# Squares behind each update of x, norms and LayerNorm steps at other places in the order of a fused decoder layer

## The diff under test

Five things in the list of steps and in the programs that follow it:

- `sq` is now a step for one chunk. At the end of each FFN and in the output projection the square of a chunk follows the update of that chunk by one step (B's output projection by two), where before all eight squares of a half stood together, later in the list. Each `norm` and `h` that reads those squares moves up in the list too: for A behind B's first down projections, for the first tile's B and for H likewise earlier, for the second norm of FFN2's A behind the first output projection of B.
- The squares for the next tile's A stand among FFN2's second half of up projections, one chunk after each; its `norm` and `h` too, where before they stood among FFN2's down projections.
- In the first FFN of tiles 1 to 3 the first half of the up projections goes over A and B in blocks of 8 and 3 columns of the FFN, where before it was all 11 for A and then all 11 for B. B's squares, norm and `h` stand 2 to 3 steps earlier.
- A's LayerNorm step `ln` stands ahead of p(B,2) and p(B,3), and B's `st` and `ln` ahead of all eight of A's `wo`. A one-element Ln in front of each `ln` on ScalarE has the function's table loaded ahead of the wait for the statistics.
- At the start GpSimd waits for all eight chunks of B's x, not four, before it asks for the rest of the first weights.

```diff
@@ -62,17 +62,32 @@
 
     out = []
 
-    def ffn(j, f, subs, ups, downs):
-
-        if f == 0:
-            blocks = GROUPS if j == 0 else ((0, FCH),)
+    def sq(j, n, s, c0, c1):
+        for c in range(c0, c1):
+            out.append(("sq", j, n, s, c))
+
+    def ffn(j, f, subs, hooks):
+
+        if f == 0 and j == 0:
+            blocks = GROUPS
         else:
             blocks = ((0, 8), (8, 3))
+
+        def up(s, fc):
+            out.append(("up", j, f, s, fc))
+            behind(("up", s, fc))
+
+        def behind(key):
+            for st in hooks.get(key, ()):
+                if st[0] == "sq":
+                    sq(*st[1:])
+                else:
+                    out.append(st)
+
         for c0, nf in blocks:
             for s in subs:
                 for fc in range(c0, c0 + nf):
-                    out.append(("up", j, f, s, fc))
-                    out.extend(ups.get((s, fc), ()))
+                    up(s, fc)
         for dg in range(2):
             for s in subs:
                 for dl in range(4):
@@ -80,26 +95,38 @@
         for g0, nf in GROUPS:
             for s in subs:
                 for fi in range(nf):
-                    out.append(("up", j, f, s, FCH + g0 + fi))
+                    up(s, FCH + g0 + fi)
         for s in subs:
             for dc in range(KC):
                 out.append(("down", j, f, s, 1, dc))
-                out.extend(downs.get((s, dc), ()))
+
+                if dc > 0:
+                    sq(j, 1 if f == 0 else 3, s, dc - 1, dc)
+                behind(("down", s, dc))
+            sq(j, 1 if f == 0 else 3, s, KC - 1, KC)
 
     for j in range(nt):
         subs = (A, B, H) if j == 0 else (A, B)
-        downs = {(B, 0): [("sq", j, 1, A)], (B, 3): [("norm", j, 1, A)], (B, 4): [("h", j, 1, A)]}
+        hooks = {("down", B, 0): [("norm", j, 1, A)], ("down", B, 1): [("h", j, 1, A)]}
         if j == 0:
             for s in subs:
                 out.append(("load", 0, s))
-            for kind in ("sq", "norm", "h"):
-                out.append((kind, 0, 0, A))
-            ups = {(A, 3): [("sq", 0, 0, B), ("norm", 0, 0, B), ("h", 0, 0, B)],
-                   (B, 3): [("sq", 0, 0, H), ("norm", 0, 0, H), ("h", 0, 0, H)]}
+            sq(0, 0, A, 0, KC)
+            out.append(("norm", 0, 0, A))
+            out.append(("h", 0, 0, A))
+            hooks[("up", A, 3)] = [("sq", 0, 0, B, 0, KC), ("norm", 0, 0, B), ("h", 0, 0, B)]
+            hooks[("up", B, 0)] = [("sq", 0, 0, H, 0, KC)]
+            hooks[("up", B, 2)] = [("norm", 0, 0, H)]
+            hooks[("up", B, 3)] = [("h", 0, 0, H)]
+            hooks[("down", H, 0)] = [("norm", 0, 1, B)]
+            hooks[("down", H, 1)] = [("h", 0, 1, B)]
         else:
-            ups = {(A, 0): [("sq", j - 1, 3, B)], (A, 2): [("norm", j - 1, 3, B)], (A, 3): [("out", j - 1, B)],
-                   (A, 6): [("sq", j, 0, B)], (A, 8): [("norm", j, 0, B)], (A, 9): [("h", j, 0, B)]}
-        ffn(j, 0, subs, ups, downs)
+            hooks[("up", A, 0)] = [("norm", j - 1, 3, B)]
+            hooks[("up", A, 1)] = [("out", j - 1, B)]
+            hooks[("up", A, 4)] = [("sq", j, 0, B, 0, 4)]
+            hooks[("up", A, 5)] = [("sq", j, 0, B, 4, KC)]
+            hooks[("up", A, 6)] = [("norm", j, 0, B), ("h", j, 0, B)]
+        ffn(j, 0, subs, hooks)
 
         def ag(s, c):
             out.append(("ag", j, s, c))
@@ -107,32 +134,22 @@
         def p(s, c):
             out.append(("p", j, s, c))
 
-        def halo():
+        last = H if j == 0 else B
+        ag(A, 0)
+        ag(A, 1)
+        out.append(("norm", j, 1, last))
+        ag(A, 2)
+        out.append(("h", j, 1, last))
+        ag(A, 3)
+        out.append(("rl", j, A))
+        for c in range(CC):
+            p(A, c)
+        if j == 0:
             for c in range(CC):
                 ag(H, c)
             out.append(("rl", j, H))
             for c in range(CC):
                 p(H, c)
-
-        ag(A, 0)
-        out.append(("sq", j, 1, B))
-        ag(A, 1)
-        ag(A, 2)
-        ag(A, 3)
-        out.append(("norm", j, 1, B))
-        out.append(("rl", j, A))
-        p(A, 0)
-        out.append(("h", j, 1, B))
-        if j == 0:
-            out.append(("sq", j, 1, H))
-        p(A, 1)
-        p(A, 2)
-        if j == 0:
-            out.append(("norm", j, 1, H))
-            out.append(("h", j, 1, H))
-        p(A, 3)
-        if j == 0:
-            halo()
         out.append(("tree", j, A))
         for c in range(CC):
             ag(B, c)
@@ -152,9 +169,9 @@
         out.append(("st", j, A, 2))
         p(B, 1)
         out.append(("st", j, A, 3))
+        out.append(("ln", j, A))
         p(B, 2)
         p(B, 3)
-        out.append(("ln", j, A))
         out.append(("tree", j, B))
         if j == 0:
             for half in range(2):
@@ -168,34 +185,39 @@
         out.append(("yr", j, A))
         for dc in range(4):
             out.append(("wq", j, A, dc))
-        for dc in range(4):
-            out.append(("st", j, B, dc))
+        for c in range(CC):
+            out.append(("st", j, B, c))
+        out.append(("ln", j, B))
+        for dc in range(KC):
             out.append(("wo", j, A, dc))
-        out.append(("ln", j, B))
-        for dc in range(4, KC):
-            out.append(("wo", j, A, dc))
+            if dc > 0:
+                sq(j, 2, A, dc - 1, dc)
+        sq(j, 2, A, KC - 1, KC)
         out.append(("yr", j, B))
         for dc in range(KC):
             out.append(("wq", j, B, dc))
-        out.append(("sq", j, 2, A))
         for dc in range(KC):
             out.append(("wo", j, B, dc))
-            if dc == 4:
+            if dc == 0:
                 out.append(("norm", j, 2, A))
-            if dc == 5:
+            if dc == 1:
                 out.append(("h", j, 2, A))
+            if dc > 1:
+                sq(j, 2, B, dc - 2, dc - 1)
+        sq(j, 2, B, KC - 2, KC)
         if j + 1 < nt:
             out.append(("load", j + 1, A))
 
-        ups = {(A, 0): [("sq", j, 2, B)], (A, 2): [("norm", j, 2, B)], (A, 3): [("h", j, 2, B)]}
-        downs = {(B, 0): [("sq", j, 3, A)], (B, 3): [("norm", j, 3, A)], (B, 4): [("out", j, A)]}
+        hooks = {("up", A, 1): [("norm", j, 2, B)], ("up", A, 2): [("h", j, 2, B)],
+                 ("down", B, 0): [("norm", j, 3, A)], ("down", B, 1): [("out", j, A)]}
         if j + 1 < nt:
-            downs[(A, 0)] = [("sq", j + 1, 0, A)]
-            downs[(A, 3)] = [("norm", j + 1, 0, A)]
-            downs[(A, 4)] = [("h", j + 1, 0, A)]
-            downs[(B, 4)].append(("load", j + 1, B))
-        ffn(j, 1, (A, B), ups, downs)
-    out.append(("sq", nt - 1, 3, B))
+
+            for c in range(KC):
+                hooks[("up", A if c < 4 else B, FCH + c % 4)] = [("sq", j + 1, 0, A, c, c + 1)]
+            hooks[("up", A, FCH + 5)] = [("norm", j + 1, 0, A)]
+            hooks[("up", A, 2 * FCH - 1)] = [("h", j + 1, 0, A)]
+            hooks[("down", B, 1)].append(("load", j + 1, B))
+        ffn(j, 1, (A, B), hooks)
     out.append(("norm", nt - 1, 3, B))
     out.append(("out", nt - 1, B))
     return out
@@ -628,15 +650,13 @@
         for st in steps:
             kind, j = st[0], st[1]
             if kind == "sq":
-                _, _, nn, s = st
-                n, i = SUB_N[s], NORM[st[1:]]
-                for c in range(KC):
-                    q = KC * i + c
-                    need.wait_ge(*x_done(j, nn, s, c))
-                    if q >= NSQ:
-                        need.wait_ge(nsq_added, sq_sums(*divmod(q - NSQ, KC)))
-                    a.activation(out=sqf[q % NSQ][:, 0:n], in_=x_of(j, s)[:, c, :],
-                                 func=AF.Square).then_inc(nsq_done, 1)
+                _, _, nn, s, c = st
+                n, i = SUB_N[s], NORM[st[1:4]]
+                q = KC * i + c
+                need.wait_ge(*x_done(j, nn, s, c))
+                if q >= NSQ:
+                    need.wait_ge(nsq_added, sq_sums(*divmod(q - NSQ, KC)))
+                a.activation(out=sqf[q % NSQ][:, 0:n], in_=x_of(j, s)[:, c, :], func=AF.Square).then_inc(nsq_done, 1)
             elif kind == "norm":
                 n, i = SUB_N[st[3]], NORM[st[1:]]
                 need.wait_ge(*full_of(st))
@@ -701,6 +721,8 @@
             elif kind == "ln":
                 s = st[2]
                 e = half_no(j, s)
+
+                a.activation(out=scrap[:], in_=epsc[:, 0:1], func=AF.Ln)
                 need.wait_ge(*free_of(("st", j, s)))
                 a.activation(out=lnV, in_=lnV, func=AF.Ln, bias=epsc[:, 1:2]).then_inc(lnr_done, 1)
                 need.wait_ge(lnr_done, 2 * e + 1)
@@ -748,18 +770,19 @@
         for st in steps:
             kind, j = st[0], st[1]
             if kind == "sq":
-                _, _, nn, s = st
-                n, i = SUB_N[s], NORM[st[1:]]
-
-                for c in range(1, KC):
-                    need.wait_ge(nsq_done, KC * i + c + 1)
-                    if sq_sums(i, c) > 1:
```

(21 more changed lines are left out.)

## The program it belongs to

```python
D_MODEL, BATCH, SEQ, D_FF = 1024, 4, 8192, 2816
D_CONV, D_POOL, CONV_WIDTH, POOL_WINDOWS = 512, 512, 31, (2, 4, 8, 16)

def _swiglu(h, w_gate, w_up, w_down):
    return (jax.nn.silu(h @ w_gate) * (h @ w_up)) @ w_down

def reference(x, ...):
    x = x + 0.5 * _swiglu(_rmsnorm(x, ffn1_norm), ffn1_w_gate, ffn1_w_up, ffn1_w_down)
    h = _rmsnorm(x, mix_norm)
    proj = h @ w_in
    a, g, p = proj[..., :512], proj[..., 512:1024], proj[..., 1024:]
    u = a * jax.nn.sigmoid(g)
    u = _causal_depthwise_conv(u, conv_dw, conv_dw_b)
    u = jax.nn.silu(_layernorm(u, conv_ln_g, conv_ln_b))
    conv_out = u @ conv_pw
    pool_out = _multiscale_pool(p, pool_w, pool_scale)   # trailing means over 2, 4, 8, 16 positions minus the token
    x = x + jnp.concatenate([conv_out, pool_out], axis=-1) @ w_out
    x = x + 0.5 * _swiglu(_rmsnorm(x, ffn2_norm), ffn2_w_gate, ffn2_w_up, ffn2_w_down)
    return _rmsnorm(x, final_norm)
```

## The kernel as it stood

| | |
|---|---|
| time, median of 3 runs (lowest to highest) | 2444.2 us (2442.65 to 2444.31) |
| profiled execution: its time; span of its slowest core (core 2) | 2443.95 us; 2442.4 us |
| busy: PE, DVE, ACT, POOL | 2272.9, 903.5, 630.9, 400.4 us |
| chain that ended last, by engine | PE 81%, DMA 7%, SyncE's queue 3%, DVE 3%, ACT 3%, issue 2% |
| most of that chain | FFN up (L519) 46%, FFN down (L532) 25% |

### Its profile

The page is one execution under the profiler, slowest core; times in us unless marked ns, Lnnn a source line. Parts: engine busy times, 40 slices in busy tenths (PEclk is TensorE's granted clock), DMA queues, the critical chain, the costliest instruction groups (busy, mean ns, idle before and its releaser), DMA issues.

```text
span 2442.4 us, 32817 instructions; the slowest of 8 cores (2425.1 to 2442.4 us)
## 1 busy us (share of the span) xinstructions
PE 2272.9 (93%) x11706; PEld 1062.1 (43%) x11706; DVE 903.5 (37%) x1402; ACT 630.9 (26%) x1083; POOL 400.4 (16%) x420
## 2 busy tenths in 40 slices
PE   4999987999979999699998999889998999979997
PEld 1444443444434446244443444534443444534443
DVE  4222444422542244532273225452246223453225
ACT  3201244301330115420142013441124111443012
POOL 1420053000001006300000001800000100440000
PEclk8999998999989999899999999999999999989998
DMA  9338445474657354536374735435537553352631
GB/s 174 45 41 107 59 68 111 80 97 57 94 123 115 52 94 75 106 49 95 49 150 82 109 57 103 71 70 82 84 59 164 86 81 59 87 94 43 95 55 70
DMA packets 215630, 206.87 MB, mean 85 GB/s; under 512 B 37552, under 2 KB 197808, under 8 KB 214448
## 3 DMA queue, kind: packets, MB, share of 16 engines
q0 software_dynamic: 168112, 159.92, 43.9%
q1 hardware_dynamic: 47360, 44.85, 6.3%
HBM read 331.06 MB, written 18.87 MB: 143 GB/s over the span
## 4 chain that ended last, share of the span: by engine, by line
PE 81%; DMA 7%; SPq 3%; DVE 3%; ACT 3%; issue 2%; POOL 0%; DVEq 0%; ACTq 0%; POOLq 0%
PE bank L519 46%; PE bank L532 25%; DMA wr<-ffn_w_up 5%; PE bank L543 4%; SPq L1068 3%; PE bank L620 2%; DVE h_sb L775 2%; PE bank L581 1%; PE bank L552 1%; DMA x_sb<-ub 1%; ACT L651 1%; PE bank L595 1%; ACT ub L715 1%; DMA wr<-ffn_w_gate 1%; DVE sqsum L760 0%
## 5 line engine op out<-in xcount | busy, mean ns | idle before, releaser
L519 PE MATMUL bank<-h_sb,wr 128*128 128x512 bf16 x5632 | 1255.1, 384 | 48.6 <-DVE h_sb L775 22.2
L519 PEld LDWEIGHTS bank<-h_sb,wr 128*128 128x128 bf16 x5632 | 555.0, 99 | 742.5 <-issue 100.7
L532 PE MATMUL bank<-actT_sb,wr 128*128 128x512 bf16 x2816 | 612.3, 379 | 0.0
L795 DVE TENSOR_TENSOR actT_sb<-bank,tmpf 128x512 bf16<-128x512 f32 x352 | 242.5, 691 | 912.8 <-PE bank L519 861.3
L662 ACT ACTIVATE tmpf<-bank 128x512 f32<-128x512 f32 (+1 forms) x374 | 214.1, 574 | 1202.0 <-PE bank L519 1201.1
L532 PEld LDWEIGHTS bank<-actT_sb,wr 128*128 128x128 bf16 x2816 | 275.3, 98 | 331.6
L807 DVE SCALAR_TENSOR_TENSOR x_sb<-bank,x_sb 128x512 f32<-128x512 f32 (+1 forms) x272 | 175.7, 661 | 321.9 <-PE bank L532 321.0
L638 ACT ACTIVATE sqf<-x_sb 128x512 f32<-128x512 f32 (+1 forms) x272 | 149.1, 601 | 184.7 <-DVE sqsum L760 136.7
L911 POOL DMA_DIRECT2D wr<-ffn_w_down x64 | 52.6, 823 | 862.1 <-PE bank L519 860.3
L911 POOL DMA_DIRECT2D wr<-ffn_w_gate x47 | 42.5, 903 | 613.2 <-PE bank L532 354.2
L775 DVE SCALAR_TENSOR_TENSOR h_sb<-x_sb,vecs_sb,stt 128x512 bf16<-128x512 f32 x192 | 129.2, 747 | 19.7 <-ACT stt L654 19.4
(11 more groups left out here) (77 smaller groups left out, 864.3 us busy)
## 6 DMA issues: line engine op xcount, KB each, us to landing
wr<-ffn_w_down POOLq DMA_DIRECT2D x32, 1024.0 KB, 8.6
wr<-ffn_w_gate POOLq DMA_DIRECT2D x31, 1024.0 KB, 11.0
wr<-ffn_w_up POOLq DMA_DIRECT2D x31, 1024.0 KB, 13.9
x_sb<-xT SPq DMA_DIRECT2D x64, 256.0 KB, 11.2
outT<-x_sb SPq DMA_DIRECT2D x64, 256.0 KB, 11.7
wr<-ffn_w_gate POOLq DMA_DIRECT2D x16, 768.0 KB, 8.4
wr<-ffn_w_up POOLq DMA_DIRECT2D x16, 768.0 KB, 13.8
wr<-ffn_w_down POOLq DMA_DIRECT2D x32, 384.0 KB, 9.1
```

Of the source, the lines that this page charges most:

```text
L519: ins = t.matmul(ps[:, 0:n], lhsT=w[:, k, fi * 128:(fi + 1) * 128], rhs=h_of(s)[:, k, :], start=(k == 0), stop=(k == KC - 1))
L532: ins = t.matmul(ps[:, 0:n], lhsT=w[:, fl % 8, dl * 128:(dl + 1) * 128], rhs=act_of(s)[:, fl, :], start=(fl == 0), stop=(fl == FCH - 1))
L795: v.tensor_tensor(out=act_of(s)[:, fl, :], in0=bank[b][:, 0:n], in1=tmpf[k % NTMP][:, 0:n], op=ALU.mult).then_inc(bank_free[b], 1)
```

## Forecast, written ahead of the run

TensorE was taken as the bound, busy 2272.9 of 2442.4 us. Gains of 25 (mixing, tiles 1 to 3), 14 (first tile), 17 (tile starts), 4.5 (last norm) and 3 us (beginning) sum to 64: 2382 us predicted, range 2360 to 2412.

## Timing with the edit

New time over old: 0.9945, so faster.

The changed kernel takes 2431.64 us (median; lowest 2427.43) where the one before took 2444.26 in the same comparison: a ratio of 0.9945, 95% interval 0.9922 to 0.9967. It is faster by some 13 us, and 62 were forecast; the time lies outside the range. The gain is that of one session: where the changed kernel was taken again, its ratio to the kernel before was 0.9892 (0.9801 to 0.9982).

A forecast was written before the change was run, and what follows sets the result against it.

The forecast's parts named there:

- the late tree: Mixing, tiles 1 to 3: B's pooled-means chain on GpSimd, 29 us long, ends near 1004 us; TensorE waits some 10 us.
- 8.5 us a tile: Mixing, tiles 1 to 3: FFN2 reaches its pace near 1021 us instead of about 1029.6, 25 us over the three tiles.
- the way from the tree's end to FFN2's pace: Mixing, second tile: from B's pooled means ready near 1004 us to FFN2 at its pace near 1021 us.
- The next norm's h under B's output projection: End of mixing: h of the next norm, made during B's output projection, saves another 3 to 4 us.
- A's y some 4 us earlier: Mixing: early table load and LayerNorm ahead of two evictions of p bring A's y some 4 us earlier.
- B's wait for y: Mixing: B's y comes over 10 us earlier, so its wait, 5.98 us in the second tile, goes.
- 17 of 28 us of idle time: Start of tiles 1 to 3: third weight group needed 28 us later, B's x some 8 us earlier; 17 us won.
- The beginning: Start of the kernel: a gain of 3 us.
- the end 3.3 for 4.5: End of the kernel: the last norm's chain, 6.4 us of waits for sums of squares, shortens by 4.5 us.
- the 14 us: First tile: a gain of about 14 us, with the wait for the halo's squares gone as well.
- the halo's 5.77: First tile: TensorE's wait of 5.77 us for the halo's squares goes.

## Looking back

### Why the prediction was wrong

**Main cause.** The forecast was 62 us; 12.6 came. In tiles 1 to 3 two parts of the change took back what the others had won. A's LayerNorm in front of the last two evictions of p made GpSimd's pooled means late, and TensorE waited 31.2 us for them over three tiles on the slowest core (26.0 in the middle of the cores). The second part is the start of these tiles, where the store and load of x were pulled ahead into the transfers of the weights that TensorE needs first, and where blocks of 8 and 3 columns need B's h right behind that wait. With only the LayerNorm's place (tiles 1 to 3) and the blocks undone the kernel took 2391.4 us (2389.17 to 2419.57) against 2430.3 us (2428.67 to 2454.5) for the changed one in the same session: 39 us, most of the 49 that were missing.

**The mixing stage: the late tree was foreseen, and what follows it was mis-sized.** The prediction said that GpSimd's chain for B's pooled means, the tree, would end near 1004 us and hold TensorE for some 10 us, and that 8.5 us a tile would be left. In the trace, moved by the 12.4 us by which the stage begins earlier, it ends at 992.25 + 12.4 = 1004.65 us, and the wait is 10.34 us. The exact end is in part luck: the tree starts some 2 us sooner than the forecast implies (at 973.1 us on the same scale, where the swishes were to end near 974 and two evictions to follow) and takes 31.6 us instead of 29.

The step that failed is the way from the tree's end to FFN2's pace, 17 us in the forecast. FFN2's first down projection starts at 1091.65 us on core 1; less the 76.0 us that the 352 matmuls of the up columns take at full pace, the pace is reached at 1015.7 us, 23.4 us after the tree's end. Two rows hold the difference.

- B's output projection takes 17.4 us, where its 64 matmuls at full pace are 13.8. Its first 32 take 9.1 us (from 992.39 to 1001.45) and not 6.9, since TensorE, idle for 10 us before them, was granted a clock of 0.76 from 992 to 1002 us (a mix of the two levels, 1.2 and 2.4 GHz). The forecast has no term for that.
- The first up projections of FFN2 lose 5.9 us, where the forecast leaves some 3. VectorE makes A's h ahead of B's updates of x, so B's squares come late and the norm waits 2.32 us, again with slower matmuls behind it (a clock of 0.78 from 1021 to 1028 us). The next norm's h under B's output projection was to save 3 to 4 us; from the last output matmul to FFN2's pace it saved 1.1 us (6.0 before, 4.9 after; means over tiles 1 to 3 of the middle values of the cores).

So each of these tiles gained (572.0 - 569.5) / 3 = 0.8 us where 8.5 were forecast.

**Behind it stands a choice: to take the late tree as a price worth paying.** The prediction put A's y some 4 us earlier, by the early table load and the early LayerNorm. It came 3.2 us earlier (the matmuls that read it start 70.2 us into the stage, 73.4 before), and B's wait for y, 5.2 us a tile before, went. With A's LayerNorm alone put back behind the two evictions, A's y comes after 72.4 us, so the early place is worth 2.2 us of the 3.2, and B's wait stays away. But the early place holds B's pooled part back to 91.6 us, where with the old one it starts after 85.1 us: 6.5 us lost there, and the stretch is 8.4 us a tile longer, 189.8 us and not 181.4. No run separates the other 1.0 us of y, from the table load or the new order around it. In the first tile the opposite holds: there the old place costs 6.6 us, because ScalarE's copies of the folded weights and A's y then hold TensorE.

**The start of tiles 1 to 3: earlier x was counted as free.** The prediction took back 17 of 28 us of idle time, because the third of three weight groups is needed later and B's x arrives earlier; 4.5 us were lost instead. The waits for the third group did go. But the earlier x had no price in the sum. Its load now begins to be issued less than 1 us behind the second group's up weights, 10 us behind them in the kernel before, at a place where the DMA engines are busy for 80% or more of every 2 us (643 to 683 us). So the same 1 MB of up weights lands 33.9 us after its issue where it took 21.7 (core 1, second tile), and TensorE waits 10.3 us there. With the load cut to a sixteenth, the rest of that x left out, it lands after 17.4 us and the kernel takes 2402.2 us; with the store and load put back to their old place it lands after 26.6 us. The Trainium skill, "DMA: Bandwidth & Descriptors", section "Issuing engines are not separate DMA queues", says that transfers started by different engines run on the same 16 DMA engines and interleave; the four landing times agree.

**The two halves of that part do not add up.** Over tiles 1 to 3 the first up projections take 268.0 us with neither half (the kernel before, which differs in the other parts of the change too), 263.1 with the blocks of 8 and 3 and x at its old time, 257.0 with x early and all 11 columns of A first, and 272.5 with both. With both, B's h is wanted right after a wait for late weights, and TensorE takes it chunk by chunk, 0.29 us idle at each. The changed kernel varies by 4 us between its two profiles (272.5 and 268.7), so that the blocks alone gain is not shown, nor that both together are worse than neither. That the kernel with x early and without the blocks gains is shown: 257.0 us, and 256.7 with A's LayerNorm put back as well.

**What was right, and what was luck.** The beginning gained 2.4 us for 3 and the end 3.3 for 4.5. The first tile's stretch went from 217.2 to 201.1 us, less 3.3 us that FFN1's down projections lost to the early norm of B, where 14 were forecast. These three carry the whole measured gain. The first tile's number is in part luck: the 14 us were the 8.5 of a later tile, with the 10 us wait for the tree in them, and the halo's 5.77. The wait for the halo's squares did go; but in this tile TensorE did not wait for the tree at all (0.0 us on every core), and a wait of 8.1 us for the copies of the folded weights, which no term named, shrank to one of 3.5 us at the same place.

Open is why some cores escape the late weights: at the start of the last tile two cores of the changed kernel took 82.5 us and the others 90 to 98.5 in the same run. A core's lead over the others may matter; no run isolated it.

### What to carry to other kernels

Before moving work ahead on an engine, ask who waits for what it now delays: two evictions of 0.6 us, held back by 6 us of swishes, started a 30 us chain on another engine late. A new wait of TensorE can also cost more than its own length: 32 matmuls behind one of 10 us took 9.1 us and not 6.9. Pulling a transfer ahead is not free when the DMA engines are already busy there: what matters is which bytes the critical engine needs first. And the same order can be right in one tile and wrong in the others; read each stretch by itself.

### What the runs showed of the hardware

GpSimd's tree was itself slower in its new place: its last six additions took 7.13 us, where the same six took 5.76 us in the kernel before.

```profile
987.52 5.76 POOL L921 TENSOR_TENSOR actT_sb<-actT_sb 128x396 f32<-128x396 f32 x6
```

The stretches of these six (busy us of TensorE, its weight loads, VectorE, ScalarE and GpSimd with instructions, then clock, DMA share, GB/s), first before (core 2), then after (core 1):

```profile
987.50:993.30 5.80, 5.80 (x25) 2.95 (x24) 1.62 (x3) 0.00 (x0) 5.04 (x6) 0.64 0.02 3
```

```profile
981.80:988.90 7.10, 0.26 (x2) 0.00 (x0) 7.00 (x10) 2.65 (x5) 6.37 (x6) 0.83 0.04 12
```

VectorE is busy for 1.62 of 5.80 us in the one and for 7.00 of 7.10 us in the other, there with updates of x and the sums of squares that the change moved into this stretch. The Trainium skill, "GPSIMD Engine Reference", section "Key points", says that GpSimd shares its SBUF interfaces with VectorE and that the two contend when an instruction of VectorE has two SBUF inputs, as these sums have; the two rows agree with it. So do the other groups of six such additions on all cores of all eight traces. They took 5.75 to 5.80 us where VectorE's work beside them took one of its inputs from PSUM (but for 5% of the stretch at most; VectorE was busy for up to 52% of it), and 6.28 to 7.15 us where VectorE had two inputs in SBUF for 56 to 93% of the stretch. VectorE was also busier there, 73 to 100%; no run isolated the kind of its work from its share.
